# Moving the modulation products of a two-layer block into its merges, with the second layer's later vectors for one stream

**Trace summary.** The page is one execution under the profiler, slowest core; times in us unless marked ns, Lnnn a source line. Parts: engine busy times, 40 slices in busy tenths (PEclk is TensorE's granted clock), DMA queues, the critical chain, the costliest instruction groups (busy, mean ns, idle before and its releaser), DMA issues.

```text
span 3795.9 us, 34427 instructions
## 1 busy us (share of the span) xinstructions
PE 3081.6 (81%) x9132; PEld 1649.3 (43%) x9132; DVE 2136.8 (56%) x4936; ACT 984.5 (26%) x2897; POOL 1087.4 (29%) x848
## 2 busy tenths in 40 slices
PE   7689988777777777777777997777777889987998
PEld 5354434222232222223244863222222657774675
DVE  6887824676676676667647216676765422213223
ACT  1240012333333233323323112332332300014101
POOL 0200001555455455555521003554555000000000
PEclk9899999999999999999998999999999989998999
DMA  6125624999999899999951238999999334431343
GB/s 248 67 89 199 222 95 163 421 422 422 378 422 422 370 422 422 422 378 422 422 215 49 96 133 352 422 422 378 422 422 421 156 130 150 150 146 48 133 150 111
DMA packets 133023, 1037.42 MB, mean 273 GB/s; under 512 B 14768, under 2 KB 14896, under 8 KB 16304
## 3 DMA queue, kind: packets, MB, share of 16 engines
q0 software_dynamic: 110592, 805.36, 51.1%
q1 hardware_dynamic: 22320, 230.70, 16.1%
HBM read 1034.94 MB, written 1.05 MB: 273 GB/s over the span
## 4 chain that ended last, share of the span: by engine, by line
PE 41%; DMA 34%; issue 9%; DVE 9%; ACT 4%; POOL 3%; POOLq 0%; ACTq 0%; DVEq 0%; SPq 0%
DMA hT_b<-in_uv_tab,arena 28%; PE ring L1100 9%; PE ring L927 7%; PE wide L1017 6%; PE wide L945 4%; DMA arena<-in_uv_tab,arena 4%; PE wide L1112 4%; PE ring L1054 3%; PE ring L932 2%; POOL hT_b L1545 2%; PE ring L973 2%; DVE arena L1624 2%; DVE arena L1709 1%; PE ring L735 1%; ACT arena L1360 1%
## 5 line engine op out<-in xcount | busy, mean ns | idle before, releaser
L1017 PE MATMUL wide<-arena 128*128 128x512 f32 x2304 | 1082.5, 614 | 374.5 <-ACT arena L1366 374.5
L1545 POOL DMA_INDIRECT arena<-in_uv_tab,arena x576 | 775.0, 1346 | 632.6 <-PE wide L1017 539.4
L1979 DVE CUSTOM_DVE_ANT_0 arena<-arena,xn 128x1024 f32<-128x1024 f32 x576 | 705.2, 1225 | 426.0 <-DMA arena<-in_uv_tab,arena 414.0
L1017 PEld LDWEIGHTS wide<-arena 128*128 128x128 f32 x2304 | 421.8, 193 | 1006.6 <-ACT arena L1366 580.3
L1017 PE MATMUL wide<-hT_b,arena 128*128 128x512 f32 x768 | 358.6, 610 | 125.7 <-ACT arena L1366 125.7
L1357 ACT ACTIVATE arena<-arena 128x2 f32<-128x2 f32 x384 | 78.8, 205 | 1263.9 <-DVE arena L1979 1263.9
L1100 PE MATMUL ring<-hT_b,wbuf 128*128 128x256 f32 x1536 | 343.9, 383 | 2.5 <-ACT hT_b L1378 2.5
L1100 PEld LDWEIGHTS ring<-hT_b,wbuf 128*128 128x128 f32 x1536 | 295.6, 193 | 61.9 <-issue 23.3
L1979 DVE CUSTOM_DVE_ANT_0 hT_b<-hT_b,xn 128x1024 f32<-128x1024 f32 x192 | 235.1, 1224 | 151.6 <-DMA hT_b<-in_uv_tab,arena 151.6
L1545 POOL DMA_INDIRECT hT_b<-in_uv_tab,arena x192 | 253.1, 1318 | 229.7 <-PE wide L1017 184.1
L1017 PEld LDWEIGHTS wide<-hT_b,arena 128*128 128x128 f32 x768 | 139.7, 191 | 344.7 <-ACT arena L1366 204.0
(11 more groups left out here) (270 smaller groups left out, 3059.4 us busy)
## 6 DMA issues: line engine op xcount, KB each, us to landing
wbuf<-in_w_ffn SPq DMA_DIRECT2D x48, 1536.0 KB, 6.3
wbuf<-in_w_mod_rows SPq DMA_DIRECT2D x44, 1024.0 KB, 5.1
wbuf<-in_w_m SPq DMA_DIRECT2D x16, 2048.0 KB, 8.3
arena<-in_uv_tab,arena POOLq DMA_INDIRECT x576, 12.5
wbuf<-in_w_out SPq DMA_DIRECT2D x4, 2048.0 KB, 7.6
wbuf<-in_w_query SPq DMA_DIRECT2D x4, 2048.0 KB, 7.5
wbuf<-in_lru_in SPq DMA_DIRECT2D x4, 2048.0 KB, 11.7
wbuf<-in_w_a SPq DMA_DIRECT2D x4, 1344.0 KB, 12.1
```

The costliest lines, as they stand in the source:

```text
L1017: last = mm(wbank(g)[:, h * 512:(h + 1) * 512], dg[:, k, :], uv[k % SLOTS][:, D + h * 512:D + (h + 1) * 512], start=False, stop=False, ski ...
L1545: nc.gpsimd.indirect_dma_start(uv[k % SLOTS], None, w["uv_tab"], bass.IndirectOffsetOnAxis(ap=ixf[:, par, k:k + 1], axis=0))\
L1979: V.tensor_tensor_reduce(u, u, xn[:, t, :], 1.0, 0.0, ALU.mult, ALU.add, dots[:, par, k:k + 1]).then_inc(dot_done, 1)
```

**Timings so far.**

| what | value |
|---|---|
| median of 3 runs | 3797.12 us (3790.71 to 3799.71) |
| the profiled execution's own time | 3797.71 us |
| its span | 3795.9 us |
| TensorE matmul busy | 3081.6 us (81%) |
| VectorE busy | 2136.8 us (56%) |
| ScalarE busy | 984.5 us (26%) |
| mean granted TensorE clock | 0.964 |
| first layer, convolution taps on VectorE | 91 to 131 us |
| first layer, attention | 191 to 281 us |
| first layer, eight merges | 281 to 501 us |
| second layer, eight merges | 2110 to 2221 us |

**Reference program.**

```python
def adaln(cond, w_mod, b_mod):
    return jnp.split(jax.nn.silu(cond) @ w_mod + b_mod, 6, axis=-1)

for i in range(DEPTH):                                   # DEPTH = 2
    sh1, sc1, gt1, sh2, sc2, gt2 = adaln(c, w_mod[i], b_mod[i])
    csh1, csc1, cgt1, csh2, csc2, cgt2 = adaln(c_ctx[None, :], w_mod[i], b_mod[i])
    update_ctx = i < DEPTH - 1
    # norm, modulate by sh1/sc1; attention, Fourier mix, convolution (31 taps); merge of the three
    x, ctx = mixer_sublayer(x, ctx, (sh1, sc1, gt1), (csh1, csc1, cgt1), lp, rope, update_ctx)
    x = x + gt2[:, None, :] * peer_ffn(modulate(rmsnorm(x, g_norm2[i]), sh2, sc2), ...)
    if update_ctx:
        ctx = ctx + cgt2[:, None, :] * peer_ffn(modulate(rmsnorm(ctx, g_norm2[i]), csh2, csc2), ...)
```

**Patch.** The four items at the convolution and the eight in attention are gone from there. The first layer's eight merges now take 24 items, three each, one after each branch. The remaining 16 items (the second layer's vectors 2 to 5) go into the second layer's eight merges, two each, after the second and the third branch, and are multiplied with the condition row of `x` alone. That row is loaded again into `grow[:, 1, :]` and put through Silu in the second layer. The number of products falls from 176 to 144.

```diff
-            rest = [(0, i) for i in range(8, 24)] + [(1, i) for i in range(24)]
+            rest = [(0, i) for i in range(8, 24)] + [(1, i) for i in range(8)]
+        else:
+            rest = [(1, i) for i in range(8, 24)]
...
-        s.mod_early = mod_items(rest[0:4], (5,))
-        rest = rest[4:]
...
-        s.mod_b = mod_items(rest[0:2], (4, 5))
...
-        s.mod_b += mod_items(rest[2:8], (4, 5))
...
-            s.mods.append(mod_items(rest[8 + 4 * j:12 + 4 * j], (4, 5)))
+            share = len(rest) // DC
+            s.mods.append(mod_items(rest[share * j:share * (j + 1)], (4, 5)))
...
+                if it.kind == "w_m" and it.l == 1 and it.i == 0:
+                    sp_e.wait_ge(x_new, XNEW["exp", 0])
+                    sp_e.dma_start(grow[:, 1, :], w["crow"][0:D].partition_broadcast(P)).then_inc(crow_in, 16)
...
+                if l == 1:
+                    act.wait_ge(crow_in, 32)
+                    A(grow[:, 1, :], grow[:, 1, :], ACT.Silu).then_inc(crow_ready, 1)
...
+            def mod_products_x(it):
+                here(dve, it)
+                for m in range(2):
+                    if junk_written[m]:
+                        need(junk_written[m])
+                    ins = V.tensor_tensor_reduce(junk[m], W(it)[:, m * D:(m + 1) * D], grow[:, 1, :], 1.0, 0.0,
+                                                 ALU.mult, ALU.add, mod[:, it.l, 2 * it.i + m, 0:1])
+                    if m == 0:
+                        junk_written[0] = did(ins)
+                ins.then_inc(mod_read, 1)
+                dve.wait_ge(mod_read, it.count)
+                need(junk_written[0])
+                mods = mod[:, it.l, 2 * it.i:2 * it.i + 2, 0]
+                junk_written[1] = did(V.tensor_tensor(mods, mods, C("b_mod", it.l * 6 * DC + 2 * it.i, 2), ALU.add))
...
-                    mod_products(s.mod_early, 8 * cc, 8 * cc + 8, early_junk)
...
-                        mod_products(s.mod_b, j, j + 1)
...
-                        mod_products(s.mods[j], (0, 5, 10)[b], (5, 10, 16)[b])
+                        if l == 0:
+                            mod_products(s.mods[j], 4 * b, 4 * b + 4)
+                        elif b:
+                            mod_products_x(s.mods[j][b - 1])
+                need(junk_written[1])
+                v = scales(l, 1)
                 if l == 0:
-                    need(junk_written[1])
-                    v = scales(0, 1)
                     v = scales(1, 0)
-                    v = scales(1, 1)
-                    need(v)
+                need(v)
```

More of the change, by code:

```diff
@@ L179, in make_plan @@
         s.l, s.n, s.sets = l, (4, 2)[l], (2, 1)[l]
-        s.mod_pe, s.mod_a, rest = [], [], []
+        s.mod_pe, s.mod_a = [], []
         if l == 0:
@@ L1610, in _, with mod_products @@
             junk_written = [0, 0]
-            early_junk = kq[:, :, :, :].rearrange("p b h d -> p (b h d)")
-            early_junk = [early_junk[:, 0:D], early_junk[:, D:2 * D]]
-            def mod_products(lot, a, b, junk=junk):
+            def mod_products(lot, a, b):
                 for k in range(a, min(b, 4 * len(lot))):
@@ L1640, in scales @@
                 sc = 3 * which + 1
+                n = 1 if (l, which) == (1, 1) else 2
                 return did(V.scalar_tensor_tensor(
-                    amod[:, l, which, :, :], mod[:, l, sc * DC:(sc + 1) * DC, :], 1.0,
-                    bc(C(gname, l * DC, DC), 2, [P, DC, 2]), ALU.add, ALU.mult))
+                    amod[:, l, which, :, 0:n], mod[:, l, sc * DC:(sc + 1) * DC, 0:n], 1.0,
+                    bc(C(gname, l * DC, DC), 2, [P, DC, n]), ALU.add, ALU.mult))
             def norm(g0, tiles, l, which):
@@ L1804, in _ @@
                                         None, ALU.mult).then_inc(p_ready, 1)
-                        mod_products(s.mod_b, j, j + 1)
                 vs = {}
+                if l == 1:
+                    dve.wait_ge(crow_ready, 2)
+                    junk_written[0] = junk_written[1] = 0
                 for j in range(DC):
```

**After the run.** The edit hardly moved the run time (+0.27%).

| | before | after |
|---|---|---|
| median | 3794.78 us (12 runs, 3788.16 to 3799.71) | 3804.39 us (12 runs, 3796.33 to 3811.29) |
| ratio of after to before, 95% interval | | 1.0027 [1.0018, 1.0036] |
| the profiled execution's own time | 3797.71 us | 3796.33 us |
| its span | 3795.9 us | 3794.2 us |
| TensorE matmul busy | 3081.6 us | 3060.2 us |

The change costs 9.6 us by the medians, 7 to 14 us by the interval. The profiled execution of after is the shortest of its twelve, so its span can't be set against the other; its stretches can, and they are read here one by one. Against the kernel before, code that the change does not touch ran 2.8 us faster between 583 us and the second layer's merges and 8.2 us faster behind 2286 us, and one group of transposes at 2271 us 1.7 us faster, and that is why this span comes out shorter.

The account below looks back on a forecast made before the run. The prediction took TensorE to bound attention and the merges once products left, with late output weights delaying TensorE after each layer's last sum. Its terms summed as 3797 - 19 + 28 = 3806 us, range 3791 to 3818.

Parts of the forecast that it names:

- attention would lose 11 to 16 us, to TensorE's pace: First layer's attention: without 32 products TensorE is the limit, so the stage shrinks to its matmuls, 11 to 16 us.
- The 42 us of VectorE time: First layer's attention: taking out 32 products, at 1.22 us each plus a 0.08 us read, frees 42 us of VectorE.
- the convolution would come 5.8 us earlier: Before the first layer's convolution: without 16 products and their loads VectorE follows TensorE at once, 5.8 us earlier than 89.77.
- the merges would not get longer: Both layers' merges: products fit under TensorE's pace, about 16 us under 27.5 in the first, 5.2 under 13.7 in the second.
- the output weights would arrive late, by 13 and 10.6 us: After each layer's last sum: products, then the 2 MB load of 7.6 us; TensorE starts some 13 and 10.6 us later.
- the clock would add 3 to 5 us: Behind the two new gaps at the merges' ends: TensorE restarts at a lower clock, estimated at 3 to 5 us.
- The sum: Whole kernel: gain of about 19 us (5.8 + 13) against a loss of about 28 us, giving 3806 us.

**Why the prediction was right, and where it missed.**

**The main cause.** The kernel became 0.27% slower (9.6 us by the medians, 3794.78 to 3804.39 us) because products were put into the last merge of each layer. There they are the last readers of the buffer piece that the second half of the output weights overwrites. That 2 MB load could start only after the last sum and the products (4.7 us in the first layer, 2.4 in the second), took 7.6 and 7.7 us, and TensorE stood still for 12.5 us and 10.4 us between the last sum and the output matmuls, which had followed within 0.05 us. With the same products spread over the other merges of each layer, and none in the last ones, the kernel took 3776.89 us beside 3794.27 us of the kernel before, and both waits and their slower first tiles were gone. So the change holds a gain of some 17 us and a loss of some 28.

**That attention would lose 11 to 16 us, to TensorE's pace.** Right: it fell by 13.7 us, from 92.4 to 78.7, with TensorE busy in 64.17 of 66 us. The 42 us of VectorE time that the forecast took out were too many: a product holds VectorE for some 1.15 us before its next instruction starts, with the read beneath that, and VectorE's busy time in the stage fell from 83.62 to 48.02 us, by 35.6. The forecast did not hang on it, as some 22 of these were never on the path: TensorE's own work came up behind them. In the kernel with no products in the last merges, putting these 32 back into attention alone made it 14.2 us slower (3776.89 to 3791.11 us).

**That the convolution would come 5.8 us earlier.** This term of the sum was mis-sized. The last padded tile was written 5.2 us earlier (84.53 instead of 89.77), and attention started only 3.3 us earlier. The step that failed was carrying the earlier start to the end of the stage as if VectorE limited all of it. Behind the taps stand four Fourier pieces, in which TensorE, ScalarE and VectorE pass work round. Before, the third had to wait 2.67 us for VectorE; now the pieces follow one another in steps of 3.6 us, the second to the fourth each waiting 0.78 us for ScalarE's copy. TensorE's timeline, before:

```profile
128.10 0.67 PE L811 MATMUL ring<-arena,const 128*128 128x256 f32 x2 [0.78 <-ACT arena L1250]
...
133.59 1.22 PE L811 MATMUL ring<-arena,const 128*128 128x256 f32 x2 [2.67 <-DVE arena L1727]
...
138.87 0.67 PE L811 MATMUL ring<-arena,const 128*128 128x256 f32 x2 [0.78 <-ACT arena L1250]
```

and after:

```profile
128.40 0.67 PE L813 MATMUL ring<-arena,const 128*128 128x256 f32 x2 [0.78 <-ACT arena L1252]
...
132.00 0.67 PE L813 MATMUL ring<-arena,const 128*128 128x256 f32 x2 [0.78 <-ACT arena L1252]
...
135.60 0.67 PE L813 MATMUL ring<-arena,const 128*128 128x256 f32 x2 [0.78 <-ACT arena L1252]
```

The second piece starts 0.3 us later than before (TensorE works on the projections until 120 us either way), and the fourth 3.3 us earlier, so nothing was to be had ahead of the second piece. The step from the second piece to the third fell from 5.49 to 3.60 us, which is the wait, and the step from the third to the fourth from 5.28 to 3.60 us, which is the clock: from 133.59 to 138.80 us the kernel before was granted 0.68, with 1.22 us for what takes 0.67 otherwise, and the kernel after 1.00 from 132.00 to 136.50. So nearly half of the 3.3 us is TensorE's lower clock behind a short wait that is gone now.

**That the merges would not get longer.** Right: 221.5 us in the first layer and 111.8 us in the second, both as before, although the second layer's now carry 32 products and 16 MB more of loads. VectorE at times waited for a row block, up to 1.9 us in the first layer and 1.6 in the second, off the path.

**That the output weights would arrive late, by 13 and 10.6 us.** Right: 12.5 and 10.4 us. The products ahead of the load took 4.7 us in the first layer where 5.2 were forecast, and the load 7.6 us as forecast from the profile of the kernel before. The Trainium skill, "DMA: Bandwidth & Descriptors", section "Anatomy of one DMA — SWDGE (gpsimd) path", puts a transfer that GpSimd issues at about 2.0 us plus its bytes at 436 GB/s. For 2 MB that gives an estimate of 6.8 us, somewhat below the 7.6 and 7.7 us measured here for loads that SyncE issues; by it the two losses would have been forecast about 1.6 us smaller.

**That the clock would add 3 to 5 us.** The stretches showed 2.3 and 3.0 us: the first output tile took 16.1 and 16.95 us instead of 13.8 and 14.0. With TensorE kept busy by extra matmuls through the waits these tiles took 13.90 and 13.97 us, so the clock is the reason. But the kernel's time did not fall with that (3803.76 us), so this term is shown for the tiles and not for the total. The Trainium skill, "TensorE: Matmul & The Clock Gate", section "What's actually happening", tells of two rates, 1.2 and 2.4 GHz, the lower one after idling. A mean granted clock of 0.68 in the first wait, 0.85 in the 16 us behind it and 1.00 with the extra matmuls agrees with that.

**The sum.** Forecast was 3806 us, 19 won and 28 lost; measured were 3804.39 us, with 16.9 won and 28.2 lost in the stretches. The loss was right in its mechanism and its size; the gain was 2 us too large, with the convolution's term 2.5 us too large and attention's 0.7 us too small. That the forecast of 9 us lies so near the 9.6 us of the medians is in part luck, since the stretches give 11.3 us, the interval is 7 to 14 us, and whether the clock's 5.3 us count in full is open.

**What to carry to other kernels.**

When work is moved under a stage that has room for it, look at what the moved work reads last: in a shared weight buffer its last reader sets when the next stage's load may start, and busy shares do not show it. Leave the last turn of such a stage free of it. The same products cost 28 us with two turns filled to the end, and nothing that shows with these two left empty.

Count the gain of unloading an engine only down to the next engine's own work: of 35.6 us of VectorE time taken out of attention 13.7 came off the kernel. Look at the clock behind a wait as well as at the wait: of the 3.3 us won at the convolution 1.7 came from TensorE's full clock where a 2.67 us wait had gone.

**What the runs showed of the hardware that was not expected.**

The same 16 transposes at the second layer's second norm, behind a gap of 1.01 or 1.02 us, took 3.65 us at a granted clock of 0.50 in three kernels (before, with the extra matmuls, and with the 32 products back in attention) and 1.94 us at 1.00 in three others (after, and the two with the last merges left free of products in both layers or in the second). The gap of 7.02 us ahead of the transposes before them is the same in all six. Two lines of TensorE's timeline, before:

```profile
2263.06 3.65 PE L735 MATMUL ring<-const,hT_b 128*128 128x128 f32 x16 [1.02 <-DVE hT_b L1657]
```

and after:

```profile
2271.41 1.94 PE L737 MATMUL ring<-const,hT_b 128*128 128x128 f32 x16 [1.01 <-DVE hT_b L1675]
```

So the clock of a short burst behind a short gap differed between kernels whose work around it is equal. There is one profile of each kernel, so how much of this varies from one execution to the next is not shown; a difference of 2 us there is no evidence for or against a change.
